# A two-layer attention, retention and mixture-of-experts block in float32: feed-forward stages with five split slots for the weights in place of three, and seven landing slots in place of eleven

## The chip, the cores and the metric

The kernel runs on one core of one Trainium2 chip. The metric is the device time of one launch in microseconds (us); lower is better. Three runs of the kernel before are given, with their median, and one profiled execution with its trace.

## The reference

The input is 256 tokens of width 1024, in float32. Two layers follow one another. Each has a token mixer (three groups of dilated attention, a retention, two gated projections and an output projection) and a feed-forward part. The feed-forward part of layer 0 is one dense SwiGLU of width 2816, that of layer 1 is a mixture of eight such experts, of which every token takes its best two:

```
def swiglu(h, w_gate, w_up, w_down):
    return (jax.nn.silu(h @ w_gate) * (h @ w_up)) @ w_down

def moe_swiglu(h, w_router, b_router, w_exp_gate, w_exp_up, w_exp_down):
    logits = (h @ w_router) + b_router
    top_vals, top_idx = lax.top_k(logits, TOP_K)
    top_w = jax.nn.softmax(top_vals, axis=-1)
    combine = jnp.sum(jax.nn.one_hot(top_idx, N_EXPERTS) * top_w[..., None], axis=-2)
    out = jnp.zeros_like(h)
    for e in range(N_EXPERTS):
        out = out + combine[..., e:e + 1] * swiglu(h, w_exp_gate[e], w_exp_up[e], w_exp_down[e])
    return out
```

## The kernel before, in words

All weights are laid out on the host as **slabs** of 1 MB, [128, 2048] float32, in the order in which they are used. SyncE (SP) fetches them, one DMA each, into landing slots: four (`raw_a`) in the mixer stages, eleven (`raw_a` and seven of `raw_b`) in the feed-forward stages. A landing slot is loaded again once VectorE has done with it (semaphore `lo_done`).

Every product is made of three matmuls on float32r operands: high part by high part, high by low, low by high. So each slab is split before it is used. ScalarE copies it rounded into `w_hi` (`high`, L510; recorded at L511); VectorE subtracts that from the slab and writes the rest to `w_lo` (`low`, L1186; recorded at L1188). A slab's two parts stand in one **split slot**; there are three (`SPLIT_SLOTS`). ScalarE may fill the slot of slab k once TensorE has done with slab k-3 (`pe_done`), VectorE follows on `hi_done`, TensorE uses the slab on `lo_done`.

A **pass** is one feed-forward block, 33 slabs in the order of `ffn_order` (L54). For each of 11 groups g of 256 hidden columns there are two slabs "gu" (gate and up, rows in two halves h) and one slab "dn" (down), and "dn" of group g comes after the two "gu" of group g+1:

```
order = [("gu", 0, 0), ("gu", 0, 1)]
for g in range(1, GF):
    order += [("gu", g, 0), ("gu", g, 1), ("dn", g - 1, 0)]
return order + [("dn", GF - 1, 0)]
```

Slabs of a pass are numbered k = 0 to 32 here. There are nine passes: the dense one of layer 0, with 16 slabs of the modulation weights between its own ("ada"; VectorE multiplies and accumulates them itself, L1203, two instructions each), and eight experts in a hardware loop (`Fori`). In each expert there is a branch on the number of its tokens: above 128 it is computed for both tiles of 128 tokens (24 matmuls for a slab), else its tokens are gathered into one tile (12 matmuls). In the data used seven experts take one tile and the last one both.

On all engines the order is written out by hand. In a pass, at step k, VectorE first splits slab k+2 (`expert_split`, L1314; `ahead` in layer 0), and then does what is due for slab k (`ffn_task`, L1298). That is `act_m` = silu(gate) * up after the second "gu" of a group (L1306, printed as h_tmp), and `aT_lo` (L1311), the low part of the transposed `act_m`, after the first "gu" of the next group. ScalarE has the same order, with the Silu (L568), `aT_hi` (L573) and `w_hi`. TensorE (`ffn`, L839) transposes `act_m` of group g (L870) right after the first "gu" of group g+1, and it can do so only when `a_ready` says that `act_m` is there; "dn" of group g waits for `aT_ready`:

```
if (kind == "gu" and h == 0 and g > 0) or (kind == "dn" and g == GF - 2):
    q = g - 1 if kind == "gu" else GF - 1
    pe.wait_ge(a_ready, group_value + (q + 1))
```

Between experts three more things are done. After slab 31 TensorE gathers the next expert's tokens (L1106), ScalarE and VectorE make `xg_hi` and `xg_lo` of them (L724, L1559), and at step 32 each engine splits the next expert's slab 1 as the last of its splits. After slabs 1 and 2 TensorE puts the previous expert's result back to its tokens (`back`, L1113, two products each), and VectorE adds these to `y_sum` (L1580) after `act_m` of group 0; the second pair of products waits for the first pair's sums (`y_added`). VectorE's and ScalarE's instruction streams jump at the end of an expert back to the loop's start, read the next expert's count there, and, for one tile, jump over the code for two tiles (L1570 to L1598).

Of the kernel before, what the change touches and what calls it, by code (L numbers as in the profile page):

```python
# [26 lines left out]
P = 128  # L27
# [23 lines left out]
MIX_SLOTS, FFN_SLOTS, SPLIT_SLOTS = 4, 11, 3  # L51
PASS = 3 * GF

# [113 lines left out]

def host_constants():
# [56 lines left out]
def hybrid_block_kernel(nc, x, c_cols, b_ada, stream, experts, gain_cols, post_mix, post_ffn, w_router, b_router,  # L225
                        mix_table, perm_table, out):
    with ExitStack() as ctx:
# [7 lines left out]
        w_hi = sb("w_hi", [P, SPLIT_SLOTS, SLAB], F32R)  # L235
        w_lo = sb("w_lo", [P, SPLIT_SLOTS, SLAB], F32R)
# [78 lines left out]
        raw_b = sb("raw_b", [P, FFN_SLOTS - MIX_SLOTS, SLAB])  # L315
        hT = y_sum[:, :, :].rearrange("p t (k n) -> p (t k) n", n=T)
# [8 lines left out]
        def raw(j):  # L325
            return raw_a[:, j, :] if j < MIX_SLOTS else raw_b[:, j - MIX_SLOTS, :]

# [61 lines left out]
        def _(sp):  # L389
# [28 lines left out]
            def expert_slabs(e, ks, nth=None, e_from=None):  # L418
                for k in ks:
                    if nth == 0:  # L420
                        if LAST_USER.get(k) is not None:
                            sp.wait_ge(lo_done, LAST_USER[k] + 1)
                        if k == MIX_SLOTS:
                            sp.wait_ge(tr_psum, TR_LAYER + TR_H2)
                    else:
                        sp.wait_ge(lo_done, e * PASS + (N_STATIC + k - FFN_SLOTS + 1))
                    n = (e if e_from is None else e_from) * PASS + k
                    load_slab(sp, k % FFN_SLOTS, experts[bass.ds(n, 1), :, :].rearrange("a p n -> (a p) n"))
# [8 lines left out]
            expert_slabs(EXPERTS, range(2), e_from=0)  # L437
# [69 lines left out]
        def _(act):  # L507
            split = [0]

            def high(j, at):  # L510
                act.activation(w_hi[:, at % SPLIT_SLOTS, :], raw(j), ACT.Copy).then_inc(hi_done, 1)  # L511

            def ahead(m):

                while split[0] <= min(m, M_STATIC - 1):
# [3 lines left out]
                    if k >= SPLIT_SLOTS:  # L519
                        act.wait_ge(pe_done, k - SPLIT_SLOTS + 1)  # L520
                    high(SLOT[n], k)
# [53 lines left out]
            def expert_split(k, m0, uses):  # L575

                j = k % FFN_SLOTS
                act.wait_ge(slab_in[j], uses + 16 * (USES.get(j, 0) + k // FFN_SLOTS + 1))
                act.wait_ge(pe_done, m0 + (k - SPLIT_SLOTS + 1))
                high(j, M_STATIC + k)  # L580
# [4 lines left out]
            for l in range(LAYERS):  # L585
# [102 lines left out]
                if l == LAYERS - 1:  # L688
                    for k in range(2):
                        expert_split(k, M_STATIC, 0)  # L690
# [9 lines left out]
                if l == 0:  # L700
                    for k in range(PASS):
                        ahead(FFN_M + k + 2)
# [24 lines left out]
            gathered_high(0)  # L727

            with act.Fori(0, EXPERTS) as e:
                m0 = act.snap(e * PASS + M_STATIC)  # L730
                group0 = act.snap(e * GF + GF)
                uses = act.snap(e * (16 * (PASS // FFN_SLOTS)))
                count = act.value_load(counts[0:1, bass.ds(e, 1)], min_val=0, max_val=T)

                def expert(tiles):
                    turned = 3 if tiles == TILES else 6
                    for k in range(PASS):
                        expert_split(k + 2, m0, uses)
# [22 lines left out]
        def _(pe):  # L761
            def product(outs, xs, m_at, col, width, first, last):

                whi = w_hi[:, m_at % SPLIT_SLOTS, col:col + width]
                wlo = w_lo[:, m_at % SPLIT_SLOTS, col:col + width]
# [12 lines left out]
            def last_rows(k_xs, m, bank0):  # L778

                for t in range(TILES):  # L780
                    for i in range(2):
                        for half in range(2):
                            ins = product([ps(bank0 + 2 * t + half)], [k_xs(t, i)], m, i * 1024 + half * 512, 512,
# [5 lines left out]
            def rows_slab(m, q, total, step, x_of=xt):  # L789
# [4 lines left out]
                for i in range(2):  # L794
                    k = 2 * q + i
                    for half in range(2):
                        outs = [ps(2 * t + half) for t in range(TILES)]
                        ins = product(outs, [x_of(t, k) for t in range(TILES)], m, i * 1024 + half * 512, 512,
# [40 lines left out]
            def ffn(tiles, m_at, ready, group_value, x_of, after=None, sum_under=None):  # L839

                for k, (kind, g, h) in enumerate(FFN_ORDER):
# [3 lines left out]
                    if kind == "gu":  # L845
                        for kk in range(4):
                            kc = 4 * h + kk
                            ins = product([ps(2 * (g % 2) + t) for t in range(tiles)],
                                          [x_of(t, kc) for t in range(tiles)], m_at + k, kk * 512, 512, kc == 0, kc == KD - 1)
                    else:  # L850
                        pe.wait_ge(aT_ready, group_value + (g + 1))
                        for i in range(2):
# [3 lines left out]
                            for half in range(2):  # L856
                                ins = product([ps(4 + 2 * t + half) for t in range(tiles)], xs, m_at + k,
                                              i * 1024 + half * 512, 512, g == 0 and i == 0, g == GF - 1 and i == 1)
                    if sum_under and (kind, g) == ("dn", GF - 1):
                        last_rows(lambda t, i: (aT_hi[:, t, i * P:(i + 1) * P], aT_lo[:, t, i * P:(i + 1) * P]), m_at + k, 4)  # L860
# [28 lines left out]
            for l in range(LAYERS):  # L889
# [14 lines left out]
                def win(s):  # L904
# [9 lines left out]
                    at = m % SPLIT_SLOTS  # L914
                    if g < QK_GROUPS:

                        for kk in range(4):
                            k = 4 * h + kk
                            for b in range(4):
                                o = bank[b2][:, b // 2, (b % 2) * T:(b % 2 + 1) * T]  # L920
                                wh = w_hi[:, at, kk * 512 + b * P:kk * 512 + (b + 1) * P]
                                wl = w_lo[:, at, kk * 512 + b * P:kk * 512 + (b + 1) * P]
# [6 lines left out]
                    elif g < WIN_GROUPS - 1:  # L929
                        for kk in range(4):  # L930
                            k = 4 * h + kk
                            ins = product([ps(2 * b2 + t) for t in range(TILES)], [xt(t, k) for t in range(TILES)], m,
                                          kk * 512, 512, k == 0, k == KD - 1)
                    else:
                        for k in range(KD):
                            ins = product([ps(2 * b2 + t)[:, 0:256] for t in range(TILES)],
                                          [xt(t, k) for t in range(TILES)], m, k * 256, 256, k == 0, k == KD - 1)
# [110 lines left out]
                last_rows(lambda t, i: xt(t, 6 + i), m + 4, 0)  # L1048
# [8 lines left out]
                last_rows(lambda t, i: xt(t, 6 + i), m + 8, 0)  # L1057
# [10 lines left out]
                if l == 0:  # L1068
# [13 lines left out]
                    ffn(TILES, FFN_M, dense_ready, 0, xt, sum_under=sum_under)  # L1082
# [38 lines left out]
            with pe.Fori(0, EXPERTS) as e:  # L1121
# [32 lines left out]
                with pe.If(count > P):  # L1154
# [10 lines left out]
                    ffn(TILES, M_STATIC, dense_ready, group0, xt, dense_after)  # L1165
                with pe.Else():
                    ffn(1, M_STATIC, ready, group0, lambda t, k: (xg_hi[:, k, :], xg_lo[:, k, :]), after)
# [9 lines left out]
        def _(dve):  # L1177
# [8 lines left out]
            def low(j, at):  # L1186
                a = at % SPLIT_SLOTS
                dve.tensor_tensor(w_lo[:, a, :], raw(j), w_hi[:, a, :].bitcast(F32), ALU.subtract).then_inc(lo_done, 1)  # L1188
# [23 lines left out]
            def ahead(m):  # L1212

                while gone[0] <= PRODUCTS[min(m, M_STATIC - 1)]:
# [353 lines left out]
            gathered_low(0)  # L1568

# [78 lines left out]
```

## Time and profile before

| what | us |
|---|---|
| runs | 1795.57, 1796.85, 1799.93 |
| median of the runs | 1796.85 |
| span of the profiled execution, first to last instruction | 1792.0 |

The profiled execution's device time is not listed beside its span; the median of the runs is 4.85 us above the span. Read the page from the span and the busy shares to the chain of work, then the stages one by one: the mixer of layer 0 ends at about 315 us, its dense feed-forward at 505, the mixer of layer 1 at 790; the experts run from 816 to 1768, each single-tile one some 109 us and the last one 187. Times are counted from the span's start.

### The profile page before, as it was taken

How to read it: one execution, taken by the hardware profiler on the slowest of the kernel's cores; microseconds unless marked ns; L12 is line 12 of the kernel's file. 1: busy time of each engine (PE TensorE's matmuls, PEld its weight loads, DVE VectorE, ACT ScalarE, POOL GpSimd, SP SyncE). 2: the span in 40 equal slices, each digit the busy share in tenths (PEclk: the TensorE clock that was granted, in tenths of full speed). 3: DMA queues.
4: the chain of work that ended last, by engine and by line, in shares of the span. 5: the costliest groups of instructions: out<-in, count | busy, mean ns of one | idle time of the engine just before them, and what ended most of it. 6: DMA issues, size and time to landing. Idle time of an engine off the chain costs nothing.

```text
span 1792.0 us, 21601 instructions
## 1 busy us (share of the span) xinstructions
PE 1676.0 (94%) x7944; PEld 1366.2 (76%) x7945; DVE 1308.4 (73%) x1211; ACT 964.9 (54%) x940; POOL 93.2 (5%) x102
## 2 busy tenths in 40 slices
PE   4999997999979999889999989899998989999996
PEld 3877886788868778777878868787787877878884
DVE  7997676777678556667878878687886868855445
ACT  2344564434333445646757767677676776744332
POOL 1015020000000311100000000000000000000000
PEclk9999998999989999979999999999999999999998
DMA  8995436787329434366978979698796978955500
GB/s 333 361 334 197 157 121 251 307 310 279 118 95 381 148 141 141 117 282 229 363 277 336 343 266 368 257 346 333 287 368 254 357 282 328 373 190 188 188 24 25
DMA packets 64761, 450.51 MB, mean 251 GB/s; under 512 B 9107, under 2 KB 9107, under 8 KB 10517
## 3 DMA queue, kind: packets, MB, share of 16 engines
q1 hardware_dynamic: 63956, 449.27, 66.4%
q8 instruction: 45, 0.74, 0.2%
q14 instruction: 56, 0.45, 0.1%
q0 software_dynamic: 704, 0.05, 0.0%
HBM read 448.24 MB, written 1.05 MB: 251 GB/s over the span
## 4 chain that ended last, share of the span: by engine, by line
PE 88%; DVE 6%; issue 4%; ACT 1%; DMA 1%; DVEq 0%; SPq 0%; POOL 0%; ACTq 0%; POOLq 0%
PE ps L767 25%; PE ps L768 24%; PE ps L769 24%; PE ps L1106 2%; PE ps L870 2%; PE ps L1113 1%; PE ps L924 1%; DVE w_lo L1188 1%; PE ps L926 1%; PE ps L927 1%; PE ps L810 1%; PE ps L958 1%; DMA X<-in_x_dram 1%; PE ps L949 1%; DVE nat L1203 1%
## 5 line engine op out<-in xcount | busy, mean ns | idle before, releaser
L1188 DVE TENSOR_TENSOR w_lo<-raw_a,w_hi 128x2048 fp32r<-128x2048 f32 x189 | 434.3, 2304 | 205.3 <-ACT w_hi L511 153.9
L1188 DVE TENSOR_TENSOR w_lo<-raw_b,w_hi 128x2048 fp32r<-128x2048 f32 x186 | 425.5, 2291 | 92.8 <-ACT w_hi L511 92.3
L511 ACT ACTIVATE w_hi<-raw_a 128x2048 fp32r<-128x2048 f32 x189 | 360.4, 1911 | 148.0 <-DMA raw_a<-in_stream_dram 75.0
L511 ACT ACTIVATE w_hi<-raw_b 128x2048 fp32r<-128x2048 f32 x186 | 355.7, 1912 | 66.6 <-PE ps L769 66.6
L767 PE MATMUL ps<-w_hi,xt_hi 128*128 128x512 f32 (+1 forms) x864 | 341.9, 396 | 1.2 <-DVE xt_lo L1226 1.2
L769 PE MATMUL ps<-w_hi,xt_lo 128*128 128x512 f32 (+1 forms) x864 | 334.2, 387 | 0.0
L768 PE MATMUL ps<-w_lo,xt_hi 128*128 128x512 f32 (+1 forms) x864 | 333.5, 386 | 0.0
L767 PE MATMUL ps<-w_hi,xg_hi 128*128 128x512 f32 x616 | 258.2, 419 | 29.2 <-DVE w_lo L1188 27.6
L768 PE MATMUL ps<-w_lo,xg_hi 128*128 128x512 f32 x616 | 248.3, 403 | 0.0
L769 PE MATMUL ps<-w_hi,xg_lo 128*128 128x512 f32 x616 | 248.2, 403 | 0.0
L767 PE MATMUL ps<-w_hi,aT_hi 128*128 128x512 f32 x484 | 192.7, 398 | 2.7 <-DVE aT_lo L1311 1.5
L768 PE MATMUL ps<-w_lo,aT_hi 128*128 128x512 f32 x484 | 191.1, 395 | 0.0
L769 PE MATMUL ps<-w_hi,aT_lo 128*128 128x512 f32 x484 | 190.8, 394 | 0.0
L767 PEld LDWEIGHTS ps<-w_hi,xt_hi 128*128 128x128 f32 x864 | 162.8, 188 | 34.9 <-issue 1.9
L769 PEld LDWEIGHTS ps<-w_hi,xt_lo 128*128 128x128 f32 x864 | 162.6, 188 | 33.4
L768 PEld LDWEIGHTS ps<-w_lo,xt_hi 128*128 128x128 f32 x864 | 163.0, 189 | 32.5 <-issue 1.4
L767 PEld LDWEIGHTS ps<-w_hi,xg_hi 128*128 128x128 f32 x616 | 119.3, 194 | 60.7 <-DVE w_lo L1188 32.5
L573 ACT ACTIVATE aT_hi<-ps 128x256 fp32r<-128x256 f32 (+1 forms) x99 | 42.9, 433 | 210.5 <-PE ps L870 210.5
L769 PEld LDWEIGHTS ps<-w_hi,xg_lo 128*128 128x128 f32 x616 | 119.3, 194 | 28.4
L768 PEld LDWEIGHTS ps<-w_lo,xg_hi 128*128 128x128 f32 x616 | 119.8, 194 | 26.7 <-issue 1.9
L767 PEld LDWEIGHTS ps<-w_hi,aT_hi 128*128 128x128 f32 x484 | 91.2, 188 | 23.5 <-issue 3.0
L769 PEld LDWEIGHTS ps<-w_hi,aT_lo 128*128 128x128 f32 x484 | 91.2, 188 | 21.5
(231 smaller groups left out, 1707.8 us busy)
## 6 DMA issues: line engine op xcount, KB each, us to landing
raw_b<-in_experts_dram SPq DMA_DIRECT2D x168, 1024.0 KB, 4.8
raw_a<-in_stream_dram SPq DMA_DIRECT2D x128, 1024.0 KB, 5.6
raw_a<-in_experts_dram SPq DMA_DIRECT2D x98, 1024.0 KB, 4.9
raw_b<-in_stream_dram SPq DMA_DIRECT2D x29, 1024.0 KB, 5.1
table<-in_mix_table_dram SPq DMA_DIRECT2D x2, 576.0 KB, 6.6
X<-in_x_dram SPq DMA_DIRECT2D x1, 1024.0 KB, 10.9
G<-in_post_mix_dram SPq DMA_DIRECT2D x2, 512.0 KB, 6.8
G<-in_post_ffn_dram SPq DMA_DIRECT2D x2, 512.0 KB, 7.5
```

The costliest lines, as they stand in the source:

```text
L511: act.activation(w_hi[:, at % SPLIT_SLOTS, :], raw(j), ACT.Copy).then_inc(hi_done, 1)
L573: act.activation(aT_hi[:, 0:tiles, :], v, ACT.Copy).then_inc(aT_hi_ready, 1)
L767: pe.matmul(o, xh, whi, start=first, stop=False)
L768: pe.matmul(o, xh, wlo, start=False, stop=False)
L769: ins = pe.matmul(o, xl, whi, start=False, stop=last)
L810: ins = pe.transpose(ps(turn_bank(step))[:, i * P:(i + 1) * P], src, ident)
L870: ins = pe.transpose(ps(2 * (q % 2) + t)[:, i * P:(i + 1) * P], act_m[:, t, i * P:(i + 1) * P], ident)
L924: pe.matmul(o, wh, xt_hi[:, k, :], start=(k == 0 and b % 2 == 0), stop=False, skip_group_check=True)
L926: pe.matmul(o, wh, xt_lo[:, k, :], start=False, stop=False, skip_group_check=True)
L927: ins = pe.matmul(o, wl, xt_hi[:, k, :], start=False, stop=(k == KD - 1), skip_group_check=True)
L1106: ins = pe.matmul(ps(2 + i)[:, kk * P:(kk + 1) * P], h_nat[:, t, k * P:(k + 1) * P], pick[:, t, :], start=(t == 0), stop=(t == 1))
L1188: dve.tensor_tensor(w_lo[:, a, :], raw(j), w_hi[:, a, :].bitcast(F32), ALU.subtract).then_inc(lo_done, 1)
```

## The change

Split slots go from three to five in the feed-forward stages (`FFN_SPLITS`), landing slots from eleven to seven (`FFN_SLOTS`); the two new split slots take the SBUF of four of the landing slots. The mixer stages keep three and four. The slots of a pass are given by fixed lists. The number of slabs up to which each engine has split at step k is `SPLIT_LIMIT[k]`, and that is k+4 where the slots allow it: a pass has 33 slabs, which five does not divide, so in its middle the list has three slabs (15 to 17) in slots 2, 0, 1 and then these slots again. By these lists the limit is k+4 for k = 0 to 13 and 18 to 32, and 17, 17, 18 and 19 for k = 14, 15, 16 and 17. At k = 18 it goes to 22, three slabs at once.

```
-MIX_SLOTS, FFN_SLOTS, SPLIT_SLOTS = 4, 11, 3
+MIX_SLOTS, FFN_SLOTS = 4, 7
+MIX_SPLITS, FFN_SPLITS = 3, 5
...
+SPLIT_ROUND = [2, 0, 1, 3, 4]
+PASS_SPLIT = SPLIT_ROUND * 3 + SPLIT_ROUND[:3] + SPLIT_ROUND * 3
+PASS_LAND = [*range(7)] * 2 + [*range(5)] + [*range(7)] * 2
...
+def earlier_in_turn(slots, k):
+    return next(k - back for back in range(1, PASS + 1) if slots[(k - back) % PASS] == slots[k % PASS])
...
+def split_limit(k):
+    j = k
+    while j + 1 <= k + FFN_SPLITS - 1 and earlier_in_turn(PASS_SPLIT, j + 1) <= k - 1:
+        j += 1
+    return j
...
+SPLIT_LIMIT = [split_limit(k) for k in range(PASS)]
```

In the experts, on VectorE (ScalarE has the same two edits, with `pe_done` of the slot's earlier slab as its wait):

```
             expert_split(1, M_STATIC)
             gathered_low(0)
+            for k in range(2, FFN_SPLITS - 1):
+                expert_split(k, M_STATIC)
...
+                    split = FFN_SPLITS - 1
                     for k in range(PASS):
-                        expert_split(k + 2, m0)
+                        while split <= SPLIT_LIMIT[k]:
+                            expert_split(split, m0)
+                            split += 1
                         ffn_task(k, tiles, group0)
```

In the dense feed-forward, with ScalarE alike:

```
-                        ahead(FFN_M + min(k + 2, PASS))
+                        ahead(FFN_M + min(SPLIT_LIMIT[k], max(k + 2, PASS - 1), PASS))
                         ffn_task(k, TILES, 0)
```

The DMA of a slab waits for the slab that had its landing slot before, by the list `PASS_LAND` (seven slabs back, five for slabs 19 to 23). TensorE's instructions and their order stay as they were; only the slots that they read differ.

VectorE at the start of a single-tile expert, before (w_lo is the split, h_tmp is `act_m`, y_sum the adding back; the two splits are of slabs 2 and 3):

```order
L1188 TENSOR_TENSOR w_lo<-raw_a,w_hi 128x2048 [waits hi_done]
L1315 REGISTER_ALU
L1188 TENSOR_TENSOR w_lo<-raw_a,w_hi 128x2048 [waits hi_done]
L1302 ISA
L1304 REGISTER_ALU [waits s_ready]
L1306 TENSOR_TENSOR h_tmp<-h_tmp,ps 128x256 [waits aT_psum]
L1578 REGISTER_ALU
L1580 TENSOR_TENSOR y_sum<-y_sum,ps 128x512 [waits back_psum]
L1578 REGISTER_ALU
L1580 TENSOR_TENSOR y_sum<-y_sum,ps 128x512 [waits back_psum]
```

The same place in the changed kernel, where the two splits are of slabs 4 and 5:

```order
L1255 TENSOR_TENSOR w_lo_b<-raw_b,w_hi_b 128x2048 [waits hi_done]
L1382 REGISTER_ALU
L1255 TENSOR_TENSOR w_lo_a<-raw_b,w_hi_a 128x2048 [waits hi_done]
L1369 ISA
L1371 REGISTER_ALU [waits s_ready]
L1373 TENSOR_TENSOR h_tmp<-h_tmp,ps 128x256 [waits aT_psum]
L1647 REGISTER_ALU
L1649 TENSOR_TENSOR y_sum<-y_sum,ps 128x512 [waits back_psum]
L1647 REGISTER_ALU
L1649 TENSOR_TENSOR y_sum<-y_sum,ps 128x512 [waits back_psum]
```

The sequence is the same, and each split is two slabs further on; `act_m` of group 0 stands behind the second of them in both.

VectorE in the middle of a single-tile expert, steps 17 to 20, before (from the split of slab 19 to `aT_lo` of group 6):

```order
L1188 TENSOR_TENSOR w_lo<-raw_b,w_hi 128x2048 [waits hi_done]
L1311 TENSOR_TENSOR aT_lo<-ps,aT_hi 128x256 [waits aT_hi_ready]
L1315 REGISTER_ALU
L1188 TENSOR_TENSOR w_lo<-raw_b,w_hi 128x2048 [waits hi_done]
L1302 REGISTER_ALU
L1306 TENSOR_TENSOR h_tmp<-h_tmp,ps 128x256 [waits aT_psum,s_ready]
L1315 REGISTER_ALU
L1188 TENSOR_TENSOR w_lo<-raw_b,w_hi 128x2048 [waits hi_done]
L1315 REGISTER_ALU
L1188 TENSOR_TENSOR w_lo<-raw_a,w_hi 128x2048 [waits hi_done]
L1311 TENSOR_TENSOR aT_lo<-ps,aT_hi 128x256 [waits aT_hi_ready]
```

The changed kernel, steps 17 and 18 (from the split of slab 19 to `act_m` of group 6):

```order
L1255 TENSOR_TENSOR w_lo_a<-raw_a,w_hi_a 128x2048 [waits hi_done]
L1378 TENSOR_TENSOR aT_lo<-ps,aT_hi 128x256 [waits aT_hi_ready]
L1382 REGISTER_ALU
L1255 TENSOR_TENSOR w_lo_a<-raw_a,w_hi_a 128x2048 [waits hi_done]
L1382 REGISTER_ALU
L1255 TENSOR_TENSOR w_lo_b<-raw_a,w_hi_b 128x2048 [waits hi_done]
L1382 REGISTER_ALU
L1255 TENSOR_TENSOR w_lo_b<-raw_a,w_hi_b 128x2048 [waits hi_done]
L1369 REGISTER_ALU
L1373 TENSOR_TENSOR h_tmp<-h_tmp,ps 128x256 [waits aT_psum,s_ready]
```

Before, one split (slab 20) stands between `aT_lo` of group 5 and `act_m` of group 6. In the changed kernel three stand there (slabs 20, 21 and 22), and the splits of slabs 23 and 24 come between that `act_m` and `aT_lo` of group 6.

## Rows read from the trace of the kernel before

**Rows 1.** The page: its head, and busy time by engine (part 1).

```profile
span 1792.0 us, 21601 instructions
...
PE 1676.0 (94%) x7944; PEld 1366.2 (76%) x7945; DVE 1308.4 (73%) x1211; ACT 964.9 (54%) x940; POOL 93.2 (5%) x102
```

**Rows 2.** Windows: length; busy us (x) of PE, PEld, DVE, ACT, POOL; clock, DMA, GB/s.

```profile
315.00:505.00 190.00, 187.61 (x848) 153.90 (x849) 137.89 (x104) 77.51 (x60) 5.75 (x9) 0.99 0.63 239
1035.00:1145.00 110.00, 105.12 (x465) 83.87 (x464) 87.39 (x65) 74.94 (x62) 0.00 (x0) 0.97 0.83 315
```

**Rows 3.** TensorE's waits over the whole span: in total, times, longest.

```profile
PE ps L767 <- DVE w_lo L1188: 27.6, 6, 4.8
```

**Rows 4.** Timeline of TensorE, second single-tile expert to the third: start, length, instruction.

```profile
1006.93 0.38 PE L870 MATMUL ps<-perm,h_tmp 128*128 128x128 f32 x2
...
1009.93 0.40 PE L767 MATMUL ps<-w_hi,aT_hi 128*128 128x512 f32 x1
...
1012.72 0.39 PE L767 MATMUL ps<-w_hi,xg_hi 128*128 128x512 f32 x1
...
1033.47 1.88 PE L1113 MATMUL ps<-G,acc 128*128 128x512 f32 x4
1040.11 0.79 PE L767 MATMUL ps<-w_hi,xg_hi 128*128 128x512 f32 x1 [4.75 <-DVE w_lo L1188]
...
1045.37 0.38 PE L870 MATMUL ps<-perm,h_tmp 128*128 128x128 f32 x2
1045.59 1.88 PE L1113 MATMUL ps<-G,acc 128*128 128x512 f32 x4
1046.91 0.79 PE L767 MATMUL ps<-w_hi,xg_hi 128*128 128x512 f32 x1
```

**Rows 5.** Timeline of VectorE over the same stretch.

```profile
1009.57 2.29 DVE L1188 TENSOR_TENSOR w_lo<-raw_b,w_hi 128x2048 fp32r<-128x2048 f32 x1 [0.65 <-ACT w_hi L511]
...
1027.74 2.29 DVE L1188 TENSOR_TENSOR w_lo<-raw_a,w_hi 128x2048 fp32r<-128x2048 f32 x1 [1.11 <-ACT w_hi L511]
1037.77 4.49 DVE L1188 TENSOR_TENSOR w_lo<-raw_a,w_hi 128x2048 fp32r<-128x2048 f32 x2 [7.74 <-issue]
1042.18 0.41 DVE L1306 TENSOR_TENSOR h_tmp<-h_tmp,ps 128x256 f32<-128x256 f32 x1
1042.51 1.27 DVE L1580 TENSOR_TENSOR y_sum<-y_sum,ps 128x512 f32<-128x512 f32 x2
```

**Rows 6.** Timeline of ScalarE after the transposes at 1006.93.

```profile
1007.35 0.39 ACT L573 ACTIVATE aT_hi<-ps 128x256 fp32r<-128x256 f32 x1 [1.09 <-PE ps L870]
1007.63 1.91 ACT L511 ACTIVATE w_hi<-raw_b 128x2048 fp32r<-128x2048 f32 x1
```

**Rows 7.** Windows of 1 us around the stall, columns as in rows 2.

```profile
1037.00:1038.00 1.00, 0.00 (x0) 0.00 (x0) 0.23 (x1) 0.93 (x1) 0.00 (x0) 1.00 0.00 0
1039.00:1040.00 1.00, 0.00 (x0) 0.00 (x0) 1.00 (x2) 0.00 (x0) 0.00 (x0) 0.50 0.00 0
1044.00:1045.00 1.00, 1.00 (x4) 0.71 (x4) 1.00 (x1) 0.00 (x0) 0.00 (x0) 0.50 1.03 393
```

**Rows 8.** Timelines at the first expert: VectorE (two rows), TensorE (one).

```profile
815.08 0.69 DVE L1559 TENSOR_TENSOR xg_lo<-ps,xg_hi 128x512 fp32r<-128x512 f32 x1 [0.67 <-ACT xg_hi L724]
820.28 2.29 DVE L1188 TENSOR_TENSOR w_lo<-raw_a,w_hi 128x2048 fp32r<-128x2048 f32 x1 [4.51 <-issue]
...
826.27 0.38 PE L870 MATMUL ps<-perm,h_tmp 128*128 128x128 f32 x2
```

**Rows 9.** Timeline of VectorE at the start of the last expert.

```profile
1578.16 0.17 DVE L1600 COPY all_w<-route 128x2 f32 x1 [1.56 <-issue]
```

**Rows 10.** Timelines at the start of the dense feed-forward: VectorE, TensorE.

```profile
319.85 2.60 DVE L1203 SCALAR_TENSOR_TENSOR acc<-raw_a,c_act,acc 128x1024 f32<-128x1024 f32 x2
...
333.13 0.60 PE L870 MATMUL ps<-perm,h_tmp 128*128 128x128 f32 x4
```

**Rows 11.** DMA issues (part 6): size, median us from issue to landing.

```profile
raw_b<-in_experts_dram SPq DMA_DIRECT2D x168, 1024.0 KB, 4.8
```

More of the change, by code:

```diff
@@ L50 @@
 SLAB = 2048
-MIX_SLOTS, FFN_SLOTS, SPLIT_SLOTS = 4, 11, 3
+MIX_SLOTS, FFN_SLOTS = 4, 7
+MIX_SPLITS, FFN_SPLITS = 3, 5
 PASS = 3 * GF
+SPLIT_ROUND = [2, 0, 1, 3, 4]
[9 more added lines that the diff above has]
+SPLIT_LIMIT = [split_limit(k) for k in range(PASS)]
+PASS_USES = [PASS_LAND.count(j) for j in range(FFN_SLOTS)]
 def ffn_order():
@@ L165, with split_slots @@
 SLOT, BEFORE, USE, LAST_USER, USES = slab_slots()
+def split_slots():
+    slot, before, last, at = [], [], {}, 0
+    for m, n in enumerate(PRODUCTS):
+        if SLABS[n][0] in ("gu", "dn"):
+            j, at = PASS_SPLIT[m - FFN_M], 0
+        else:
+            j = at % MIX_SPLITS
+            at += 1
+        slot.append(j)
+        before.append(last.get(j))
+        last[j] = m
+    return slot, before
+SPLIT, SPLIT_BEFORE = split_slots()
 def host_constants():
@@ L761, in _, with product @@
         def _(pe):
-            def product(outs, xs, m_at, col, width, first, last):
-                whi = w_hi[:, m_at % SPLIT_SLOTS, col:col + width]
-                wlo = w_lo[:, m_at % SPLIT_SLOTS, col:col + width]
+            def product(outs, xs, at, col, width, first, last):
+                whi = w_hi(at)[:, col:col + width]
+                wlo = w_lo(at)[:, col:col + width]
                 for o, (xh, xl) in zip(outs, xs):
@@ L797, in rows_slab @@
                         outs = [ps(2 * t + half) for t in range(TILES)]
-                        ins = product(outs, [x_of(t, k) for t in range(TILES)], m, i * 1024 + half * 512, 512,
+                        ins = product(outs, [x_of(t, k) for t in range(TILES)], SPLIT[m], i * 1024 + half * 512, 512,
                                       k == 0, k == total - 1)
@@ L848, in ffn @@
                             ins = product([ps(2 * (g % 2) + t) for t in range(tiles)],
[L849 removed]
+                                          [x_of(t, kc) for t in range(tiles)], PASS_SPLIT[k], kk * 512, 512, kc == 0, kc == KD - 1)
                     else:
@@ L856, in ffn @@
                             for half in range(2):
-                                ins = product([ps(4 + 2 * t + half) for t in range(tiles)], xs, m_at + k,
+                                ins = product([ps(4 + 2 * t + half) for t in range(tiles)], xs, PASS_SPLIT[k],
                                               i * 1024 + half * 512, 512, g == 0 and i == 0, g == GF - 1 and i == 1)
                     if sum_under and (kind, g) == ("dn", GF - 1):
-                        last_rows(lambda t, i: (aT_hi[:, t, i * P:(i + 1) * P], aT_lo[:, t, i * P:(i + 1) * P]), m_at + k, 4)
+                        last_rows(lambda t, i: (aT_hi[:, t, i * P:(i + 1) * P], aT_lo[:, t, i * P:(i + 1) * P]), PASS_SPLIT[k], 4)
                     else:
@@ L1568, in _ @@
             gathered_low(0)
+            for k in range(2, FFN_SPLITS - 1):
+                expert_split(k, M_STATIC)
             with dve.Fori(0, EXPERTS) as e:
```

88 lines of the change are left out of this document (54 added, 34 removed).

## The prediction

> **What bounds the kernel now.** I read the page first, then the windows by stage, then TensorE's waits, and last the timelines of the places where it waits. TensorE is busy for 94% of the span, no other engine for more than 76% [rows 1]. In the dense feed-forward it works 187.6 of 190 us; in a single-tile expert 105.1 of 110 us, beside 87.4 us on VectorE and 74.9 on ScalarE [rows 2]. So inside a pass splitting is already fast enough, and a gain can come only from the 5 us that are missing. The waits name them: TensorE waits for `w_lo` six times, 27.6 us in all, 4.8 at most [rows 3]. There are seven single-tile experts, so six passages from one to the next, and the timeline shows one of these waits: back products at 1033.47, then 4.75 us of nothing, slab 2 at 1040.11 [rows 4]. Behind it the clock is low: full in 1037 to 1038, half (1.2 GHz) in 1039 to 1040 and still in 1044 to 1045 [rows 7]. Slab 2 takes 1040.11 to 1045.37 = 5.26 us where a slab takes 2.79 (1009.93 to 1012.72) [rows 4], 2.5 us more. Six passages cost 6 x (4.75 + 2.5) = 43 us.
>
> Why is `w_lo` late there? VectorE starts the last split of an expert at 1027.74 and the next one at 1037.77, with 7.74 us idle that no semaphore explains ("issue") [rows 5]. Between the two it jumps back, loads the count and jumps over the two-tile code. At the last expert, where it jumps back but not over, 1.56 us are idle; at the first, where it only jumps over, 4.51 [rows 8, 9]. So the time goes with the jumps and not with the weights. The Trainium skill says why, in "Runtime: NRT & Kernel Launch", section "Instruction fetch mechanics": a taken branch to code that the engine does not hold must fetch it by DMA first. By that rule the pause stays as it is with any number of split slots, as in my sum; by the wait's name alone (late weights) the change would take all of the 43 us. The trace agrees with the rule as far as three different pauses at three different jumps can show it.
>
> **The passages.** The change lets VectorE reach the jump with slabs 2 and 3 of the next expert already split. TensorE then runs slab 2 at once: the back products end at 1040.11 - 4.75 = 1035.36, slab 2 at 1038.15. But then it transposes `act_m` of group 0, and that is what is late next. On VectorE `act_m` still stands behind two splits, now those of slabs 4 and 5. The last split before the jump also keeps its place, behind `xg_lo`, which hangs on TensorE's gather. So VectorE resumes at 1037.77 as before, its two splits take 4.49 us, and `act_m` is done at 1042.18 + 0.41 = 1042.59 [rows 5]. TensorE waits 1038.15 to 1042.6, 4.5 us. After the transposes its second back products need the sums of the first; those end at 1042.51 + 1.27 = 1043.78 [rows 5], 0.9 us more. I let the clock stay low for as long after work resumes as before, 5.2 us, that is until 1047.85. At half pace the transposes take 0.4 us (0.22 before), the back products 2.4 instead of 1.32 (1045.59 to 1046.91) [rows 4], ending at 1046.3, and the first 1.55 us of slab 3 lose 0.7. Slab 3 thus ends as if it had begun at 1047.0 at full pace; before it began at 1046.91. Net +0.1 us, for six passages **+1 us**: one wait in the place of another. Bounds: -1 us each if the clock comes back sooner, +2 if it comes back late and VectorE, behind by two splits, delays `aT_lo` too.
>
> **The first expert.** Here nothing waits before: `act_m` is done at 820.28 + 4.49 - 0.08 + 0.41 = 825.1, with 4.49 us for the pair of splits as in rows 5, and TensorE wants it at 826.27 [rows 8]. The change puts the splits of slabs 2 and 3 ahead of the jump. ScalarE starts on them when `xg_hi` is done, 815.05, since `xg_lo` starts right behind it at 815.08 [rows 8]. With 1.91 us for a `w_hi` [rows 6], VectorE splits slab 2 from 817.0 and slab 3 until 821.5. The jump adds 4.51 us of idle time from there (826.0), or 5.2 us from the start of the last instruction (824.5). Two splits and `act_m` take 4.8 more: 829.3 to 830.8. TensorE waits 3.0 to 4.5 us, then 0.9 for the sums, and if the clock falls as in rows 7 some 2 us more. Between 3.9 and 7.4 I take **+6 us**, as 4.5 us is near the 4.75 after which the clock was seen low.
>
> **The middle of a pass.** Let T be the end of slab 17. Transposes are followed by `aT_hi` after 0.42 us, the next `w_hi` 0.28 later (1006.93, 1007.35, 1007.63) [rows 4, 6], and the next `w_lo` starts 1.94 after that (1009.57) [rows 5]. So slab 20, whose split waits for slab 17's slot, is begun by VectorE at T + 2.64. A split takes 2.2 us when others follow (4.49 for two). Three in a row end at T + 9.3, `act_m` of group 6 at T + 9.7. TensorE has run slab 18 with the transposes before it (3.00, from 1006.93 to 1009.93), then 19 and 20 (2.79 each), and wants it at T + 8.6: **1.1 us** of waiting. Before, one split was in the way, and no such wait is in the trace. Then VectorE splits slabs 23 and 24 and makes `aT_lo` of group 6: 9.6 + 4.4 + 0.4 = T + 14.4. TensorE, going on at T + 9.7, is through slab 21 at T + 12.7 and wants it for slab 22: **1.7 us**. After that the step of three slabs is 8.6 us on TensorE against 3 x 2.2 + 0.41 + 0.42 = 7.4 on VectorE, and it catches up. Sum 2.8 us for each of seven single-tile experts, **+19.6 us**. Bounds: 1.1 if the second wait does not come, 4 if the waits add up with those of `aT_hi`. With two tiles a slab takes twice as long (5.6 us), `act_m` is due at T + 16.8, and the same three splits are hidden; in the dense pass one or two ada slabs at 2.6 us [rows 10] come in between and still fit. So the last expert and the dense middle cost nothing; if that cover were gone, another 3 us each.
>
> **The start of the dense pass.** The first ada pair starts at 319.85, when slab 1 is split [rows 10]. Before `act_m` of group 0 VectorE now has two ada slabs (2.6 each) and slabs 2, 3, 4 and 5 (2.2 each): 319.85 + 14.0 = 333.9, `act_m` at about 334.6 with 0.7 for its two tiles. TensorE wants it at 333.13 [rows 10]: **+1.5 us** (0 to 3).
>
> **At nothing:** the landing slots. A slab lands 4.8 us after its issue [rows 11] and is used seven slabs after its slot comes free, five in the middle: 14 us or more at 2.8 each. DMA is at 83% in an expert [rows 2], and a longer pass lowers that. If this cover fails, a landing late by its full 4.8 us in each of nine passes costs 43 us. The two more slabs prefetched at the end for no use land beside the last expert's products.
>
> **Sum:** 1 + 6 + 19.6 + 1.5 = +28 us against the profiled span of 1792.0, so a span of 1820. The median of the runs stands 4.85 above the span, and I add the difference to it: 1796.85 + 28 = 1825.
>
> **Rivals.** (a) *The passage is hidden after all and the kernel gets faster.* This needs `act_m` by 1038.15, so a pause on VectorE shorter by 4.4 us or more. The jump's time is not the same everywhere (7.74, 4.51, 1.56), and the change moves VectorE's loop by three instructions. If it became 1.56, the six passages give back 43 us, the first expert costs little, the middles still cost 20: 1796.85 - 43 + 21 = 1775. Against it: the jumps are the same ones over the same length of code. 9%. (b) *The middle costs little*, as VectorE is not as far behind as I work out: +8.5 us from the rest and up to 3, 1805 to 1808. 9%. (c) *Seven landing slots are too few*: 1825 + 43 = 1868. Against it DMA's slack above. 5%. (d) *The change does not do what it says, or gains and losses cancel*: 1797. 5%.
>
> **How the numbers follow.** My forecast has 72% and is the predicted time, 1825. Its own terms, at their bounds not all at once, give 1810 to 1840. The range leaves out (a), (c) and (d), 19% in all, and reaches down to 1804 to hold (b) too: 1804 to 1840. What a measurement of this kernel can tell from no change is 0.3%, 5.4 us. Faster is (a), 9%; same is (d), 5%; slower the rest, 86%.
>
> **What would show it.** In the profile after: TensorE's idle time ends by `act_m` (h_tmp) at its transposes and no longer by `w_lo`, once for each of seven single-tile experts, about 4.5 us long; two short idle times of 1 to 2 us in the middle of each; VectorE's "issue" pause still near 7.7. A single-tile expert takes about 112 us instead of 109. I am wrong if the transposes after slab 2 do not wait, if the pause has another length, or if ScalarE waits for landings.

## The result and the profile after

The changed kernel takes 1828.03 us (median of 4 runs, 1827.48 to 1833.13) and the kernel before 1796.21 (4 runs, 1793.62 to 1799.93). The ratio is 1.0188 (95% interval 1.0168 to 1.0207): 31.8 us slower, where 28 were predicted, and inside the predicted range of 1804 to 1840.

The profiled execution of the changed kernel took 1833.13 us, 5 us more than its other runs; that of the kernel before took 1793.62 beside its span of 1792.0. So only 1.6 to 1.8 us lie around a span. The 4.85 us that the prediction added were mostly scatter from run to run.

The page after (its head, part 1, and the first line of part 4, the chain that ended last by engine):

```profile
span 1831.3 us, 21657 instructions
...
PE 1686.5 (92%) x7944; PEld 1365.6 (75%) x7945; DVE 1309.5 (72%) x1213; ACT 965.4 (53%) x942; POOL 93.0 (5%) x102
...
PE 79%; DVE 10%; issue 7%; ACT 2%; DMA 1%; DVEq 0%; SPq 0%; POOL 0%; ACTq 0%; POOLq 0%
```

TensorE's busy time is up by 10.5 us against [rows 1], for the same 7944 matmuls: more of them ran at the half clock. The rest of the longer span is idle time. TensorE's waits, in total, times, longest:

```profile
PE ps L938 <- DVE h_tmp L1373: 37.9, 15, 4.3
...
PE ps L835 <- DVE aT_lo L1378: 13.0, 8, 1.6
...
PE ps L1181 <- DVE y_sum L1649: 3.6, 7, 0.5
```

The six waits for `w_lo` of [rows 3] are gone. In their place stand waits for `act_m` (h_tmp) and `aT_lo`. ScalarE waits for landings about as it did before, 68.9 us against 75.0 and nearly all of it in the mixers, and for none of the experts' slabs. Timeline of TensorE from the first single-tile expert to the second (start, length, instruction, idle time before it):

```profile
942.95 1.88 PE L1181 MATMUL ps<-G,acc 128*128 128x512 f32 x4
944.27 0.80 PE L835 MATMUL ps<-w_hi_a,xg_hi 128*128 128x512 f32 x1
...
951.94 0.69 PE L938 MATMUL ps<-perm,h_tmp 128*128 128x128 f32 x2 [4.32 <-DVE h_tmp L1373]
953.13 3.78 PE L1181 MATMUL ps<-G,acc 128*128 128x512 f32 x4 [0.51 <-DVE y_sum L1649]
955.93 1.42 PE L835 MATMUL ps<-w_hi_b,xg_hi 128*128 128x512 f32 x1
```

And of VectorE:

```profile
937.24 2.29 DVE L1255 TENSOR_TENSOR w_lo_b<-raw_a,w_hi_b 128x2048 fp32r<-128x2048 f32 x1 [1.11 <-ACT w_hi_b L561]
947.06 2.29 DVE L1255 TENSOR_TENSOR w_lo_b<-raw_b,w_hi_b 128x2048 fp32r<-128x2048 f32 x1 [7.52 <-issue]
949.27 2.29 DVE L1255 TENSOR_TENSOR w_lo_a<-raw_b,w_hi_a 128x2048 fp32r<-128x2048 f32 x1
951.47 0.42 DVE L1373 TENSOR_TENSOR h_tmp<-h_tmp,ps 128x256 f32<-128x256 f32 x1
951.80 1.28 DVE L1649 TENSOR_TENSOR y_sum<-y_sum,ps 128x512 f32<-128x512 f32 x2
```

Slab 2 runs at 944.27 without a wait. TensorE then stands 4.32 us for `act_m`. VectorE paused 7.52 us ("issue", 7.74 in [rows 5]) and then made two splits, now into other slots, ahead of `act_m` at 951.47. Windows of 1 us of the same stretch; the clock is the third number from the right:

```profile
954.00:955.00 1.00, 1.00 (x2) 0.34 (x1) 1.00 (x1) 0.85 (x1) 0.00 (x0) 0.50 0.99 401
957.00:958.00 1.00, 1.00 (x4) 0.71 (x4) 1.00 (x2) 0.00 (x0) 0.00 (x0) 0.50 0.73 262
959.00:960.00 1.00, 1.00 (x6) 0.84 (x5) 0.84 (x1) 0.00 (x0) 0.00 (x0) 1.00 0.58 238
```

The clock is half (1.2 GHz) in 954 to 955 and 957 to 958 and full again in 959 to 960. The four back products took 3.78 us, against 1.88 in [rows 4]. In finer windows the clock was low from 951.6 to 958.4, for 6.8 us, as long as it was before (1038.5 to 1045.3). But before, 1.6 us of that lay inside the wait; here it fell 0.3 us before the wait ended, and work ran at half pace for 6.5 us.

The first expert, on VectorE and then on TensorE:

```profile
827.39 2.28 DVE L1255 TENSOR_TENSOR w_lo_b<-raw_a,w_hi_b 128x2048 fp32r<-128x2048 f32 x1
834.02 2.29 DVE L1255 TENSOR_TENSOR w_lo_b<-raw_b,w_hi_b 128x2048 fp32r<-128x2048 f32 x1 [4.34 <-issue]
...
838.43 0.41 DVE L1373 TENSOR_TENSOR h_tmp<-h_tmp,ps 128x256 f32<-128x256 f32 x1
```

```profile
838.90 0.65 PE L938 MATMUL ps<-perm,h_tmp 128*128 128x128 f32 x2 [4.33 <-DVE h_tmp L1373]
840.09 3.78 PE L1181 MATMUL ps<-G,acc 128*128 128x512 f32 x4 [0.55 <-DVE y_sum L1649]
842.89 1.42 PE L835 MATMUL ps<-w_hi_b,xg_hi 128*128 128x512 f32 x1
```

The middle of the first expert, on TensorE; the same two waits, 0.97 and 1.64 or 1.63 us, come in all seven single-tile experts:

```profile
897.50 0.44 PE L938 MATMUL ps<-perm,h_tmp 128*128 128x128 f32 x2 [0.97 <-DVE h_tmp L1373]
...
902.33 0.47 PE L835 MATMUL ps<-w_hi_b,aT_hi 128*128 128x512 f32 x1 [1.64 <-DVE aT_lo L1378]
```

The start of the dense pass, on TensorE:

```profile
336.49 0.66 PE L938 MATMUL ps<-perm,h_tmp 128*128 128x128 f32 x4 [1.38 <-DVE h_tmp L1373]
```

Where the time went, by the start of each expert's gather (first product of L1106 or L1174) in the two profiled executions:

| stretch | before | after | difference | predicted |
|---|---|---|---|---|
| start of the run to first gather | 808.22 | 816.17 | +7.9 | +1.5 |
| first expert | 103.74 | 114.86 | +11.1 | +8.8 |
| next six, together | 656.1 | 676.1 | +20.0 | +17.8 |
| last expert | 192.68 | 192.98 | +0.3 | 0 |

Of the 7.9 us ahead of the experts only about 2 belong to the change: the wait of 1.38 at 336.49, and 0.6 more in the rest of the dense pass, in pieces too small to name. The other 5.9 lie in the two mixers. In the first it is 1.8, net, where the clock fell at 250 to 256 and again at 276 to 282. In the second it is 4.1: one wait of 2.6 us for `qkT`, and falls of the clock at 548 to 556 and 738 to 744, less 1.6 us because the clock was low for a shorter time at 512 to 526. None of these four falls is in the profile before. Two of them, and the wait:

```profile
250.00:256.00 6.00, 5.02 (x23) 4.27 (x22) 3.64 (x5) 4.08 (x6) 0.00 (x0) 0.72 0.01 3
738.00:744.00 6.00, 5.03 (x23) 4.33 (x24) 3.88 (x6) 3.72 (x5) 0.00 (x0) 0.72 0.01 3
```

```profile
PE ps L992 <- DVE qkT L1416: 2.6, 1, 2.6
```

The change moves no instruction in the mixers. The wait for `qkT` is in no profile of e1 to e4 and e6, whose mixer code is the same, and of the four falls the first two are in the profile of e4 (at 253 and 280) and not in those of e2, e3 and e6. The changed kernel's three other runs have spans of 1825.7 to 1826.5, 5 us below the profiled one, which fits with these 5.9 being scatter.

### The profile page after: what moved, and what is told of

It is laid out like the page before. It is cut to its first block, busy times and chain, and to the rows that moved or that the text cites. A ratio compares the mean times of both kernels' runs of the same rounds, so it can differ in the third digit from the quotient of the medians.

```text
span 1831.3 us, 21657 instructions
## 1 busy us (share of the span) xinstructions
PE 1686.5 (92%) x7944; PEld 1365.6 (75%) x7945; DVE 1309.5 (72%) x1213; ACT 965.4 (53%) x942; POOL 93.0 (5%) x102
## 4 chain that ended last, share of the span: by engine, by line
PE 79%; DVE 10%; issue 7%; ACT 2%; DMA 1%; DVEq 0%; SPq 0%; POOL 0%; ACTq 0%; POOLq 0%
PE ps L835 22%; PE ps L836 22%; PE ps L837 22%; DVE w_lo_a L1255 3%; PE ps L1181 2%; PE ps L1174 2%; DVE w_lo_b L1255 1%; PE ps L938 1%; PE ps L878 1%; ACT w_hi_a L561 1%; PE ps L992 1%; PE ps L994 1%; PE ps L995 1%; DMA raw_a<-in_stream_dram 1%; DVE h_tmp L1316 1%
## 5 line engine op out<-in xcount | busy, mean ns | idle before, releaser
L1255 DVE TENSOR_TENSOR w_lo_a<-raw_a,w_hi_a 128x2048 fp32r<-128x2048 f32 x190 | 437.3, 2304 | 152.2 <-ACT w_hi_a L561 150.2
L561 ACT ACTIVATE w_hi_a<-raw_a 128x2048 fp32r<-128x2048 f32 x190 | 362.8, 1911 | 141.5 <-PE ps L837 72.5
L835 PE MATMUL ps<-w_hi_a,xt_hi 128*128 128x512 f32 (+1 forms) x752 | 298.7, 397 | 1.2 <-DVE xt_lo L1293 1.2
L837 PE MATMUL ps<-w_hi_a,xt_lo 128*128 128x512 f32 (+1 forms) x752 | 291.0, 387 | 0.0
L836 PE MATMUL ps<-w_lo_a,xt_hi 128*128 128x512 f32 (+1 forms) x752 | 290.6, 386 | 0.0
L1255 DVE TENSOR_TENSOR w_lo_a<-raw_b,w_hi_a 128x2048 fp32r<-128x2048 f32 x78 | 177.9, 2289 | 31.7 <-ACT w_hi_a L561 31.5
L1255 DVE TENSOR_TENSOR w_lo_b<-raw_a,w_hi_b 128x2048 fp32r<-128x2048 f32 x68 | 155.0, 2290 | 34.2 <-ACT w_hi_b L561 33.0
L835 PE MATMUL ps<-w_hi_a,xg_hi 128*128 128x512 f32 x420 | 172.1, 410 | 1.5 <-DVE xg_lo L1626 1.5
L837 PE MATMUL ps<-w_hi_a,xg_lo 128*128 128x512 f32 x420 | 166.0, 395 | 0.0
L836 PE MATMUL ps<-w_lo_a,xg_hi 128*128 128x512 f32 x420 | 165.5, 394 | 0.0
```

Source lines behind the costliest of these rows:

```text
L561: act.activation(w_hi(at), raw(j), ACT.Copy).then_inc(hi_done, 1)
L835: pe.matmul(o, xh, whi, start=first, stop=False)
L836: pe.matmul(o, xh, wlo, start=False, stop=False)
L837: ins = pe.matmul(o, xl, whi, start=False, stop=last)
L1255: dve.tensor_tensor(w_lo(at), raw(j), w_hi(at).bitcast(F32), ALU.subtract).then_inc(lo_done, 1)
```

## Experiments

The theory: VectorE jumps at the passage and is late by the same time whatever lies in the split slots; what stands behind its look-ahead splits is then late, and so it is behind the three splits at step 18. The rivals: the layout (two arrays of slots, seven landing slots) costs the time, or late weights do. The kernel before was timed again beside the runs (median 1794.38 beside e1 to e4, 1794.83 beside e6 to e9), and the ratios go by that; the changed kernel was not, so that a difference to its 1828.03 can be off by some 2 us.

**e1, the middle in two steps.** The limit goes up by one slab at a time from step 18, so that two splits at most stand before `act_m` of group 6:

```
+SPLIT_LIMIT = SPLIT_LIMIT[:18] + [k + 3 for k in range(18, 24)] + SPLIT_LIMIT[24:]
```

> The limits of steps 18 to 23 are cut to k+3, so that the three splits at step 18 become two, and one more is made up at step 24. Theory (splits queued ahead of act_m and aT_lo on VectorE hold TensorE): the waits of 0.97 and 1.64 us in the middle of each of the seven single-tile experts give way to two waits of about 0.7 us for aT_lo (slabs 22 and 28), so about 1.2 us less in each expert, 8 to 10 us in all: 1818 to 1820 us against 1828 of the changed kernel. Rival (the five-slot list itself, or fewer landing slots, slows the middle, as slabs land late): the order of splits has no effect, 1828 us, and ScalarE is seen waiting for landings.

Measured: 1815.0 us (1814.06 to 1816.62), ratio to before 1.0113 (1.0096 to 1.013). That is 13.0 less than the changed kernel, more than expected. The two waits of each middle (0.97 and 1.64) are gone, and two of 0.63 or 0.64 us for `aT_lo` have come in their place; the waits at the passages stay at 4.0 to 4.4. But experts take 110.4 and 111.5 us by turns. Two windows each behind the passage at 946.3 and behind that at 1056.7:

```profile
949.00:950.00 1.00, 1.00 (x2) 0.34 (x1) 1.00 (x3) 0.00 (x0) 0.00 (x0) 0.50 1.01 401
951.00:952.00 1.00, 1.00 (x6) 0.82 (x5) 0.85 (x2) 0.00 (x0) 0.00 (x0) 1.00 0.58 205
1057.00:1058.00 1.00, 0.50 (x3) 0.10 (x2) 1.00 (x3) 0.54 (x2) 0.00 (x0) 0.50 1.08 459
1062.00:1063.00 1.00, 1.00 (x4) 0.81 (x3) 1.00 (x2) 0.00 (x0) 0.00 (x0) 0.50 0.90 377
```

With nearly the same wait (4.16 and 4.24 us) the clock was low for 3.4 us in the one (947.4 to 950.8) and 6.8 in the other (1056.7 to 1063.5). In the changed kernel the six passages all show the longer stretch (experts 112.6 to 112.8). So of the 13.0 us the middles give (2.6 - 1.3) x 7 = 9.1, as expected, and three cheaper passages some 3 x 1.1 = 3.4, which the expectation did not hold.

**e2, the task first at the passage.** Slab 4 is split only behind `act_m` of group 0, and up to step 17 the limit is k+2; the three splits at step 18 stay:

```
+SPLIT_LIMIT = [3, 3] + [k + 2 for k in range(2, 18)] + SPLIT_LIMIT[18:]
```

> The limits of steps 0 and 1 are cut to 3 and those of 2 to 17 to k+2, so that after the jump VectorE makes act_m of group 0 before it splits slab 4; the burst of three at step 18 stays. Theory (the wait at the passage is the time of the two splits ahead of act_m, and the jump's pause alone is covered by four slabs split ahead): the wait of 4.2 us at the transposes falls to under 1 us, the clock stays full, a single-tile expert goes from 112.7 to about 106 us, seven of them give back 45 to 50 us: 1780 us, plus or minus 4, faster than the kernel before (1796). The waits in the middle stay at 1.0 and 1.6 us. Rival (the pause of 7.5 us on VectorE is not covered whatever stands behind it): TensorE waits as long as before, at another instruction, 1828 us.

Measured: 1776.46 us (1775.44 to 1779.39), ratio 0.99 (0.9883 to 0.9916). The same five slots, the same landing slots and the same weights are now 51.6 us faster than in the changed kernel, and faster than before. VectorE, timeline at the same passage:

```profile
932.30 0.42 DVE L1374 TENSOR_TENSOR h_tmp<-h_tmp,ps 128x256 f32<-128x256 f32 x1 [7.52 <-issue]
932.64 1.28 DVE L1650 TENSOR_TENSOR y_sum<-y_sum,ps 128x512 f32<-128x512 f32 x2
933.83 2.28 DVE L1256 TENSOR_TENSOR w_lo_b<-raw_b,w_hi_b 128x2048 fp32r<-128x2048 f32 x1
```

The pause is as it was, 7.52 us, but `act_m` comes right after it, in place of 4.4 us later. TensorE at the same place:

```profile
932.77 0.44 PE L939 MATMUL ps<-perm,h_tmp 128*128 128x128 f32 x2
933.97 1.98 PE L1182 MATMUL ps<-G,acc 128*128 128x512 f32 x4 [0.76 <-DVE y_sum L1650]
```

The transposes wait less than 0.3 us, the back products 0.76 for the sums, the clock stays full at all six passages, and experts take 105.8 us (the first 107.2).

**e3, both.** 

> Both edits of the two runs before this one. Theory: the gains add up, as they are in different places: 1768 to 1774 us, an expert of 104.5 us, the first included. Rival (what TensorE does not wait for here it waits for later, as VectorE is the engine that limits an expert once the waits are gone): no more than 3 us below the run with the task first at the passage.

```
+SPLIT_LIMIT = [3, 3] + [k + 2 for k in range(2, 18)] + [k + 3 for k in range(18, 24)] + SPLIT_LIMIT[24:]
```

Measured: 1768.54 us (1765.88 to 1771.58), ratio 0.9856 (0.9839 to 0.9873), 59.5 below the changed kernel, where the parts alone give 13.0 + 51.6 = 64.6. The 3.4 us of e1's cheaper passages cannot come twice, as here the clock does not fall at a passage at all; that would be most of the difference. It beats both kernels, with experts of 104.3 to 105.0 us (the first 106.7).

**e4, lead of two.** The changed kernel's slots and layout, with the lead of the kernel before (two slabs split ahead, limit k+2):

```
-SPLIT_LIMIT = [split_limit(k) for k in range(PASS)]
+SPLIT_LIMIT = [k + 2 for k in range(PASS)]
...
-            for k in range(2, FFN_SPLITS - 1):
+            for k in range(2, 2):
...
-                    split = FFN_SPLITS - 1
+                    split = 2
```

> The changed kernel with its five split slots and seven landing slots, but a limit of k+2 at all steps and two slabs split ahead of the loop, so the order of work of the kernel before. Theory (slots and their places cost nothing, all of the 32 us comes from the order): 1796 us, within 4 us, with six waits for w_lo of 4.6 us at slab 2 and none for act_m. Rival (seven landing slots in place of eleven, or the longer ScalarE code, cost a part of it): 1805 us or more.

Measured: 1791.66 us (10 runs, 1789.63 to 1793.86), ratio 0.9981 (0.9972 to 0.9991). TensorE's waits:

```profile
PE ps L835 <- DVE w_lo_a L1255: 27.1, 6, 4.7
```

The six waits of [rows 3] are back, and layout and landing slots cost nothing (0.2% less, if anything), which rules out the first rival. So the whole loss of the change is its order.

**e6, one split first.** Between e2 and the change: one split ahead of `act_m` of group 0.

```
+SPLIT_LIMIT = [4, 4] + [k + 3 for k in range(2, 14)] + SPLIT_LIMIT[14:]
```

> The changed kernel with limits 4 at steps 0 and 1 and k+3 up to step 13, so that one split (slab 4) stands ahead of act_m of group 0 after the jump, where the changed kernel has two and the run with the task first none. Theory (each split ahead of act_m costs TensorE its own 2.2 us at the passage): the wait at the transposes is about 2.1 us in each single-tile expert, against 4.2 and under 0.8. Whether the clock falls after a wait of that length is open: if it stays full, an expert takes about 108 us and the kernel 1794 to 1799 us; if it falls as it does after 4.2 us, some 3 us more in each, 1815 us. Rival (a fixed cost of the passage that the number of splits does not set): 1828 or 1776 us, as in one of the two other versions.

Measured: 1802.32 us (7 runs, 1797.88 to 1806.21), ratio 1.0045 (1.0031 to 1.0058). The waits at the transposes are 1.91 to 2.19 at the six passages; in the first expert, where the pause is 4.3 us, there is none, which the expectation had wrong. With none, one and two splits ahead of `act_m` TensorE waits under 0.3, about 2.0 and about 4.2 us at a passage, some 2 us more for each split of 2.2. The clock did not take it in steps. TensorE at the first two of these passages:

```profile
937.46 0.44 PE L939 MATMUL ps<-perm,h_tmp 128*128 128x128 f32 x2 [2.19 <-DVE h_tmp L1374]
938.65 1.98 PE L1182 MATMUL ps<-G,acc 128*128 128x512 f32 x4 [0.76 <-DVE y_sum L1650]
...
1045.53 0.44 PE L939 MATMUL ps<-perm,h_tmp 128*128 128x128 f32 x2 [2.13 <-DVE h_tmp L1374]
1046.72 3.46 PE L1182 MATMUL ps<-G,acc 128*128 128x512 f32 x4 [0.76 <-DVE y_sum L1650]
```

The first kept the full clock (back products 1.98, 108.1 us to the next gather). The second lost it (3.46), and its expert took 109.5; one took 111.0. A wait of 2 us, then, had the clock fall in most passages here but not in all. The six passages also show what the clock costs by itself, as their waits are nearly equal: it was low for 0, 3.4 and 6.8 us ahead of the experts of 108.1, 109.5 (four of them) and 111.0 us, so 1.4 us for each 3.4.

**e7, no branch.** The kernel before without the `If`: every expert runs the one-tile code, and the loop with its load of the count stays. The last expert leaves out its tokens beyond 128, so only the seven others can be compared.

```
-                with dve.If(count > P):
-                    ...
-                with dve.Else():
+                if True:
```

> The kernel before, without the branch on the number of tokens: all eight experts are computed as one tile, on all three engines (so the last expert leaves out the tokens beyond 128), and the two-tile code is gone. The loop, its count load and every wait stay. Theory (the pause of 7.6 us on VectorE is made of the jump back and the jump over the two-tile code): with no code to jump over, the pause falls to 3.1 us or less (7.57 - 4.51), w_lo for slab 2 is there in time or nearly, and a single-tile expert takes 102 to 105 us instead of 109.3. Rival (the pause is the count load, or the loop itself): it stays above 6 us, with waits of 4.6 us at slab 2 as before.

Measured: 1656.21 us, a single run; experts 102.6 us (the first 103.83), against 109. VectorE at the first passage:

```profile
919.85 2.29 DVE L1174 TENSOR_TENSOR w_lo<-raw_a,w_hi 128x2048 fp32r<-128x2048 f32 x1 [1.11 <-ACT w_hi L511]
924.62 4.49 DVE L1174 TENSOR_TENSOR w_lo<-raw_a,w_hi 128x2048 fp32r<-128x2048 f32 x2 [2.48 <-ACT w_hi L511]
929.03 0.42 DVE L1292 TENSOR_TENSOR h_tmp<-h_tmp,ps 128x256 f32<-128x256 f32 x1
```

No "issue" pause is left; the 2.48 us are a wait for ScalarE. TensorE has no wait for `w_lo`. The loop still jumps back, so the pause of [rows 5] needs the two-tile code. Whether by the jump over it or by making the loop longer e7 alone cannot say, as it takes away both; the first expert, with a jump over it and none back, pauses 4.51 us, so the jump over has a price of its own.

The traces also hold the loading of code: part 3 of the page counts DMA queues of kind "instruction" (packets, MB, share of 16 engines), first in the kernel before and then in e7.

```profile
q8 instruction: 45, 0.74, 0.2%
q14 instruction: 56, 0.45, 0.1%
```

```profile
q8 instruction: 34, 0.56, 0.1%
q14 instruction: 18, 0.15, 0.0%
```

In the single transfers of the trace before, q14 moves 8 KB five times for each passage; two of these, at 1032.0 and 1035.6, lie inside the pause of [rows 5] (1030.0 to 1037.8). In e7 neither queue moves anything from 918 to 1577 us, through all six passages. The Trainium skill, "Runtime: NRT & Kernel Launch", section "Instruction fetch mechanics", puts such a pause down to a taken branch to code that is not held and must be fetched by DMA. The traces agree: with the two-tile code there are transfers and a pause of 7.2 to 8.0 us at each passage (the kernel before and e1 to e4), without it neither. Which engine q14 serves stands in no row.

**e8, one tile first.** The kernel before with the branch turned round, so that the one-tile code follows the test directly and the two-tile code is behind it:

```
-                with dve.If(count > P):
+                with dve.If(count < P + 1):
```

> The kernel before with the branch turned round on all three engines: the one-tile code stands first and is entered without a jump over the other, and the two-tile code is jumped over at the expert's end, before the jump back. Theory (pauses go with jumps to code that is not at hand): the forward jump moves from the expert's start to its end, so VectorE's pause at the first expert (4.51 us) shrinks to 1 us or so; at the passages the sum of both jumps is what counts, and it may stay near 7.6 us or shrink, as the forward jump's target is now only the jump back: 1765 to 1796 us. Rival (only the number of jumps counts): passages as before, 1794 to 1798 us.

Measured: 1798.21 us (10 runs, 1794.69 to 1803.33), ratio 1.0022 (1.0012 to 1.0033). The first expert has no pause any more (VectorE's first split there waits 3.06 us for ScalarE). At the passages it stays, VectorE and then TensorE:

```profile
918.36 2.29 DVE L1188 TENSOR_TENSOR w_lo<-raw_a,w_hi 128x2048 fp32r<-128x2048 f32 x1 [1.11 <-ACT w_hi L511]
928.63 2.29 DVE L1188 TENSOR_TENSOR w_lo<-raw_a,w_hi 128x2048 fp32r<-128x2048 f32 x1 [7.98 <-issue]
```

```profile
922.40 0.50 PE L767 MATMUL ps<-w_hi,xg_hi 128*128 128x512 f32 x1 [3.74 <-issue]
```

Nothing is gained: the pause goes with the jump from the end of the one-tile code over the other one and back to the loop's start, and TensorE now has one of its own, 3.74 us, at the first passage; a transfer of 16 KB on the instruction queue q8, from 921.5 to 922.5, lies at its end. The last expert pays too, 198.07 us in place of 192.68: VectorE pauses 11.70 us ahead of it (1.56 in [rows 9]), as it now jumps over the one-tile code as well.

**e9, both and one tile first.** e3 with e8's edit.

> The changed kernel with both edits of the limits (as in the run named both), and the branch turned round. Theory: there the pause of 7.5 us is covered but for about 1.5 us at each passage; if turning the branch round shortens the pause, these waits go too and it is 1758 to 1766 us; if not, as without it, 1766 to 1771 us.

Measured: 1786.19 us (1784.69 to 1788.73), ratio 0.9954 (0.9939 to 0.9969): 17.7 slower than e3, and the expectation missed. VectorE at the second passage:

```profile
1029.32 2.29 DVE L1256 TENSOR_TENSOR w_lo_b<-raw_a,w_hi_b 128x2048 fp32r<-128x2048 f32 x1 [1.11 <-ACT w_hi_b L562]
1041.27 0.42 DVE L1374 TENSOR_TENSOR h_tmp<-h_tmp,ps 128x256 f32<-128x256 f32 x1 [9.66 <-issue]
```

Here the pause is 9.66 us, in e8 it was 7.98, and five passages wait 1.95 to 2.23 us for `act_m`; TensorE pauses for 4.0 us once. With these waits the clock fell at two of the five passages only. Why the pause grew when the branch was turned round in this kernel stays open.

## Why the prediction was right, and where its sizes were off

- **The bound and the pause: shown.** The pause on VectorE kept its length with five slots (7.52 and 4.34 us at the two kinds of jump; 7.74 and 4.51 before), and e7 ties it to the two-tile code. Rival (a) needed it 4.4 us shorter.
- **The passages: mechanism right, size off.** Predicted were a wait of 4.5 for `act_m`, 0.9 for the sums and the clock low for 5.2 us after work resumes, net +0.1 us each; in the trace they are 4.32, 0.51 and 6.3 to 6.6, net about +0.7 (3.3 an expert, less 2.6 in its middle), so +4.4 for six and not +1, the largest miss. Slab 3 begins 12.98 us after the back products (955.93 - 942.95), near the predicted 1046.3 - 1033.47 = 12.8. What was too small is the loss behind it: 955.93 to 958.4 at half pace loses 1.25 us, not 0.7. The step that failed is "I let the clock stay low for as long after work resumes as before": the clock was low for as long in all as before, 6.8 us, but only 0.3 of it lay in the wait, and not 1.6. The sums were ready when they were expected, 1.2 us after the transposes began; the second wait is 0.5 and not 0.9 because the transposes themselves, at half clock, took 0.69 of that time and not 0.4.
- **The first expert: +8.5 where +6 was taken.** The range of that term ended at 7.4 with 4.5 + 0.9 + 2. Measured: 4.33 and 0.55 of waiting, and 3.3 us of half clock (1.9 on the back products, 1.4 from 842.89 until about 845.8), besides some 0.3 us at the gather. The value should not have been taken below the upper end, since the clock fell here as at the passages.
- **The middle: right.** 0.97 and 1.64 measured for 1.1 and 1.7 predicted, 2.6 in each of seven experts, 18.3 in place of 19.6. e1 gives back 9.1 of it, and shows that they are the splits at step 18.
- **The dense start: right in size,** 1.38 for 1.5, and the clock stayed full behind it. The dense pass as a whole is some 2 us longer.
- **Landing slots at nothing: shown** by e4 for a lead of two, and for the lead of four by the changed kernel's own profile, where ScalarE waits for none of the experts' slabs. So rival (c) falls.
- **From span to device time: wrong in form.** 4.85 us were added to the profiled span; 1.6 to 1.8 lie around it. It shifted nothing in the difference, as the forecast started from the median and added 28.
- **The end on record:** +28 against +31.8 measured. The terms of the experts come to 26.6 (6 + 1 + 19.6) and measured 31.1 (11.1 + 20.0); the 4.5 us between are more half clock than was taken (3.4 at the passages, 2.5 at the first expert), less 1.3 in the middles.

What stays open: why the clock came back sooner at some passages than at others after waits of the same length. What its fall costs beside the wait is measured (e6).

## What to carry to other kernels

On an engine that works in order, more look-ahead does not make a late result earlier: count what stands in the queue between the pause and the result that the bounding engine wants next, and put that task first (e2) before adding depth. Test the deeper buffer and the order of work apart: here the slots alone made the kernel 0.2% faster (e4), with the changed kernel's order they made it 1.9% slower, and with the due task first and the burst spread they made it 1.4% faster (e3). Where the number of slots does not divide the length of a fixed pass, look at the step at which the lookahead catches up: three slabs at once cost 2.6 us an expert, and raising the limit by one at a time halves that (e1).

## What was not expected of the hardware

- After waits of nearly equal length the clock came back at different times: low for 3.4 us after 4.16 of waiting and for 6.8 after 4.24 (e1); and after some 2 us it fell at five of six passages in e6 and at two of five in e9. For one and the same wait an expert's time then differs by 1.1 us (e1) to 2.9 us (e6), so a cost model with one number for "a stall" cannot be closer than that.
- The clock fell at four places in the mixers of the changed kernel's profiled execution and at none of them in the profile of the kernel before, whose mixers have the same instructions.
- A jump over unused code costs VectorE 4.51 us at the first expert and, with the jump back, 7.4 to 7.7 at each passage (the kernel before). Turning the branch round moves the pause rather than removing it (e8); once it even grew, to 9.66 us (e9). ScalarE makes the same jumps, behind 1.12 us of work that may cover a part, and the trace of the kernel before has it idle for 0.17 us there, ahead of 1029.43; why it pays so much less stays open.
